# A LayerNorm whose mean and gain are applied by VectorE in one operation and whose 1/sqrt(variance) is applied afterwards by ScalarE

**Profiler page.** How to read it: one execution, slowest core, us unless ns; L and a number is a source line. 1 busy time by engine, 2 the same in 40 slices (tenths; PEclk the granted TensorE clock), 3 DMA queues, 4 the chain that set the end, 5 groups by cost and what they waited for, 6 DMA issues and landing times.

```text
span 2903.6 us, 55270 instructions; the slowest of 8 cores (2887.5 to 2903.6 us)
## 1 busy us (share of the span) xinstructions
PE 2701.7 (93%) x20688; PEld 1929.9 (66%) x20688; DVE 1554.0 (54%) x2738; ACT 735.0 (25%) x1719; POOL 426.7 (15%) x444
## 2 busy tenths in 40 slices
PE   4988997999999999999879999989999999999993
PEld 3655586667767867866744445866786686686683
DVE  1476646454455355355664765546535535544566
ACT  2633303521121022022135331152202202202212
POOL 3300004300110010010262000241001001001005
PEclk8999999999999999999989999999999999999997
DMA  9633270643543543543776325444354344344332
GB/s 145 128 49 59 45 160 16 126 74 61 96 75 60 95 73 57 97 74 60 127 189 124 59 45 107 105 94 86 62 89 80 62 85 84 64 80 87 65 61 116
DMA packets 81557, 248.23 MB, mean 85 GB/s; under 512 B 7442, under 2 KB 36242, under 8 KB 76178
## 3 DMA queue, kind: packets, MB, share of 16 engines
q0 software_dynamic: 60048, 199.95, 41.5%
q1 hardware_dynamic: 21252, 44.74, 4.7%
HBM read 427.81 MB, written 16.78 MB: 153 GB/s over the span
## 4 chain that ended last, share of the span: by engine, by line
PE 78%; DVE 7%; issue 5%; ACT 5%; DMA 3%; POOL 1%; DVEq 0%; POOLq 0%; another core or an unknown queue 0%; ACTq 0%
PE ps L405 52%; PE ps L551 16%; PE ps L519 5%; PE ps L541 2%; ACT arena L595 2%; DMA arena<-x 1%; DVE arena L789 1%; ACT arena L577 1%; DMA arena<-w_in 1%; DVE arena L739 1%; DVE arena L838 1%; DVE ps L737 1%; ACT arena L566 1%; DVE arena L783 1%; ACT arena L673 1%
## 5 line engine op out<-in xcount | busy, mean ns | idle before, releaser
L405 PE MATMUL ps<-arena 128*128 128x342 bf16 (+4 forms) x11232 | 1727.4, 315 | 53.4 <-DMA arena<-x 37.1
L405 PEld LDWEIGHTS ps<-arena 128*128 128x128 bf16 x11232 | 1084.4, 98 | 674.3 <-issue 79.1
L551 PE MATMUL ps<-arena 128*128 128x256 bf16 x4928 | 550.6, 275 | 32.7 <-DVE arena L914 24.9
L551 PEld LDWEIGHTS ps<-arena 128*128 128x128 bf16 x4928 | 485.2, 99 | 97.9 <-issue 38.0
L624 ACT ACTIVATE arena<-ps 128x342 f32<-128x342 f32 x528 | 237.9, 453 | 1209.1 <-PE ps L405 1209.0
L889 DVE TENSOR_SCALAR arena<-arena 128x1024 f32<-128x1024 f32 x176 | 132.0, 750 | 545.0 <-ACT arena L624 544.3
L914 DVE TENSOR_TENSOR arena<-arena,ps 128x256 f32<-128x256 f32 x384 | 157.4, 417 | 200.9 <-PE ps L551 186.4
L519 PE MATMUL ps<-arena 128*128 128x256 bf16 (+1 forms) x2176 | 246.3, 276 | 4.1 <-DVE arena L850 2.2
L945 POOL DMA_DIRECT2D arena<-w_up x176 | 116.0, 661 | 905.1 <-PE ps L405 669.8
L519 PEld LDWEIGHTS ps<-arena 128*128 128x128 bf16 (+1 forms) x2176 | 212.6, 98 | 35.7 <-issue 7.3
L895 DVE SCALAR_TENSOR_TENSOR arena<-arena 128x1024 f32<-128x1024 f32 x176 | 226.0, 1284 | 18.8 <-DVE arena L892 0.5
(11 more groups left out here) (73 smaller groups left out, 1247.8 us busy)
## 6 DMA issues: line engine op xcount, KB each, us to landing
arena<-w_up POOLq DMA_DIRECT2D x176, 512.0 KB, 6.8
arena<-w_down POOLq DMA_DIRECT2D x64, 704.0 KB, 7.2
arena<-w_in POOLq DMA_DIRECT2D x68, 512.0 KB, 6.6
arena<-xtm SPq DMA_DIRECT2D x16, 1024.0 KB, 22.3
arena<-w_out POOLq DMA_DIRECT2D x16, 1024.0 KB, 10.7
out<-arena SPq DMA_DIRECT2D x16, 1024.0 KB, 4.1
arena<-ln SPq DMA_DIRECT2D x8, 1024.0 KB, 10.1
arena<-x POOLq DMA_DIRECT2D x8, 512.0 KB, 19.3
```

What stands on the lines that cost most here:

```text
L405: ins = pe.matmul(ps[:, b, 0:n], w[:, kc, :], src[:, kc, t0:t0 + n], start=(kc == 0), stop=(kc == KC - 1))
L551: ins = pe.matmul(ps[:, b, 0:NW], hT[cq][:, r * 128:(r + 1) * 128], w[:, cq, :], start=(cq == 0), stop=(cq == CQ - 1))
```

**Timings so far.**

| | us |
|---|---|
| median of 3 runs | 2903.16 |
| lowest and highest | 2897.17, 3002.02 |
| profiled execution | 2905.09 |
| its span (slowest core) | 2903.6 |
| spans of all cores | 2887.5 to 2903.6 |

**Task.**

```python
def layer_norm(x, g, b):
    xf = x.astype(jnp.float32)
    mu = jnp.mean(xf, axis=-1, keepdims=True)
    var = jnp.mean(jnp.square(xf - mu), axis=-1, keepdims=True)
    y = (xf - mu) * lax.rsqrt(var + LN_EPS) * g.astype(jnp.float32) + b.astype(jnp.float32)
    return y.astype(x.dtype)

def reference(...):
        proj = jnp.einsum("bsd,de->bse", x, w_in[l])
        ...                                       # sliding-window attention and a short gated convolution
        mix = jnp.concatenate([attn, conv], axis=-1)
        y = jnp.einsum("bsm,md->bsd", mix, w_out[l])
        x = layer_norm(DEEPNORM_ALPHA * x + y, ln1_g[l], ln1_b[l])
        u = jnp.einsum("bsd,df->bsf", x, ffn_w_up[l])
        u = causal_depthwise_conv(u, ffn_conv_w[l])
        a, g = jnp.split(u, 2, axis=-1)
        y = jnp.einsum("bsf,fd->bsd", jax.nn.silu(a) * g, ffn_w_down[l])
        x = layer_norm(DEEPNORM_ALPHA * x + y, ln2_g[l], ln2_b[l])
    return x
```

**Patch.** Before, a row was normalised by ScalarE as z * rstd + nmean (nmean = -mean * rstd), and VectorE multiplied by g after that. Now VectorE computes (z - mean) * g in one operation right after `bn_aggr`, without being put off; ScalarE takes the root of variance + eps straight from `mv` (eps as a bias) meanwhile, VectorE forms the reciprocal after its pass, and ScalarE multiplies the row by it. The GpSimd shift now waits for ScalarE. Two small VectorE operations (adding eps, forming nmean) are gone. In LayerNorm 1 the casts follow one row behind instead of two, and the transposes two rows behind instead of three.

```diff
--- before.py
+++ after.py
@@ -201,7 +201,7 @@
         st = ca.get(F32, [NB + 1, ND, 6])
         mv = ca.get(F32, [NB + 1, 2])
         rstd = ca.get(F32, [NB + 1])
-        nmean = ca.get(F32, [NB + 1])
+        eps = ca.get(F32, [1])
         kc_ = ca.get(BF16, [128])
         vc = ca.get(BF16, [128])
         convc = ca.get(F32, [8, 2])
@@ -309,11 +309,13 @@
             rows = ROWS[u]
             order = [("wo", n, r) for n, r in row_tail(rows, 2)]
             after = {}
-            for k in range(2, len(rows) - 2):
-                after["wo", ND - 1, rows[k]] = [("cast", 0, rows[k - 2])] + [("T", 0, rows[k - 3])] * (k > 2)
-            after["wo", 4, rows[-1]] = [("cast", 0, rows[-4]), ("T", 0, rows[-5])]
-            after["wo", 5, rows[-1]] = [("cast", 0, rows[-3])]
-            after["wo", 6, rows[-1]] = [("T", 0, rows[-4])]
+            for k, r in enumerate(rows):
+                after["wo", ND - 1, r] = [("scale", 0, r)]
+                if k < len(rows) - 2:
+                    after["wo", ND - 1, r] = ([("T", 0, rows[k - 2])] * (k > 1) + [("scale", 0, r)]
+                                              + [("cast", 0, rows[k - 1])] * (k > 0))
+            after["wo", 4, rows[-1]] = [("T", 0, rows[-4])]
+            after["wo", 6, rows[-1]] = [("cast", 0, rows[-3])]
             return [x for item in order for x in [item] + after.get(item, [])]
 
         def up_order(u):
@@ -587,13 +589,18 @@
                 act.activation(out=mixT[:, 2 * p:2 * p + 2, q0:q0 + nq], in_=ps[:, b, 0:2 * nq].rearrange("p (a b) -> p a b", a=2),
                                func=AF.Copy).then_inc(free[b], 1)
 
-            def normalise(u, key, r):
+            def root(u, key, r):
                 nr = 2 if r == HALO else 128
-                act.wait_ge(ln_step.s, ln_step.at((key, r, "var")))
-                act.activation(out=rstd[0:nr, r:r + 1], in_=rstd[0:nr, r:r + 1], func=AF.Sqrt).then_inc(sd_ready.s, sd_ready.up((key, r)))
-                act.wait_ge(ln_step.s, ln_step.at((key, r, "nm")))
-                act.activation(out=zrow(r), in_=zrow(r), func=AF.Identity, bias=nmean[0:nr, r:r + 1],
-                               scale=rstd[0:nr, r:r + 1]).then_inc(normed.s, normed.up((key, r)))
+                act.wait_ge(ln_step.s, ln_step.at((key, r, "mv")))
+                act.activation(out=rstd[0:nr, r:r + 1], in_=mv[0:nr, r, 1:2], func=AF.Sqrt, bias=eps[0:nr, :]).then_inc(
+                    sd_ready.s, sd_ready.up((key, r)))
+
+            def scale(u, key, r):
+                nr = 2 if r == HALO else 128
+                act.wait_ge(ln_step.s, ln_step.at((key, r, "rs")))
+                act.wait_ge(scaled.s, scaled.at((key, r)))
+                act.activation(out=zrow(r), in_=zrow(r), func=AF.Copy, scale=rstd[0:nr, r:r + 1]).then_inc(
+                    normed.s, normed.up((key, r)))
 
             def row_cast(u, r):
                 k = ROWS[u].index(r)
@@ -627,6 +634,7 @@
                     act.activation(out=acc_a, in_=acc_a, func=AF.Silu).then_inc(silu_done.s, silu_done.up((u, ch)))
 
             act.wait_ge(const_in[3].s, 16)
+            act.wait_ge(set_up.s, set_up.at("eps"))
             for u in range(NU):
                 for kind, j, t in first_order(u):
                     if kind == "k":
@@ -681,7 +689,9 @@
                     act.activation(out=x1T[:, :, 0:2], in_=x1c, func=AF.Copy).then_inc(x1_halo.s, x1_halo.up(u))
                 for kind, n, r in out_order(u):
                     if kind == "wo" and n == ND - 1:
-                        normalise(u, (u, 1), r)
+                        root(u, (u, 1), r)
+                    elif kind == "scale":
+                        scale(u, (u, 1), r)
                     elif kind == "cast":
                         row_cast(u, r)
                     elif kind == "T":
@@ -703,7 +713,8 @@
                             up(u, ch, t)
                 for n, r in down_order(u, FQ - 1):
                     if n == ND - 1:
-                        normalise(u, (u, 2), r)
+                        root(u, (u, 2), r)
+                        scale(u, (u, 2), r)
 
         @block.vector
         def _(dve):
@@ -774,19 +785,14 @@
                 dve.wait_ge(ln_step.s, ln_step.at((key, r, "bn", ND - 1)))
                 dve.bn_aggr(out=mv[0:nr, r, :], in_=st[0:nr, r, :, :].rearrange("p a b -> p (a b)")).then_inc(
                     ln_step.s, ln_step.up((key, r, "mv")))
+
+            def gain(u, key, r):
+                nr = 2 if r == HALO else 128
                 dve.wait_ge(ln_step.s, ln_step.at((key, r, "mv")))
-                dve.tensor_scalar(out=rstd[0:nr, r:r + 1], in0=mv[0:nr, r, 1:2], scalar1=1e-5, scalar2=None, op0=ALU.add).then_inc(
-                    ln_step.s, ln_step.up((key, r, "var")))
+                dve.scalar_tensor_tensor(out=zrow(r), in0=zrow(r), scalar=mv[0:nr, r, 0:1], in1=ln_g[0:nr, :], op0=ALU.subtract,
+                                         op1=ALU.mult).then_inc(scaled.s, scaled.up((key, r)))
                 dve.wait_ge(sd_ready.s, sd_ready.at((key, r)))
                 dve.reciprocal(out=rstd[0:nr, r:r + 1], in_=rstd[0:nr, r:r + 1]).then_inc(ln_step.s, ln_step.up((key, r, "rs")))
-                dve.wait_ge(ln_step.s, ln_step.at((key, r, "rs")))
-                dve.scalar_tensor_tensor(out=nmean[0:nr, r:r + 1], in0=mv[0:nr, r, 0:1], scalar=-1.0, in1=rstd[0:nr, r:r + 1],
-                                         op0=ALU.mult, op1=ALU.mult).then_inc(ln_step.s, ln_step.up((key, r, "nm")))
-
-            def gain(u, key, r):
-                nr = 2 if r == HALO else 128
-                dve.wait_ge(normed.s, normed.at((key, r)))
-                dve.tensor_tensor(out=zrow(r), in0=zrow(r), in1=ln_g[0:nr, :], op=ALU.mult).then_inc(scaled.s, scaled.up((key, r)))
 
             def statistics(u, key, r, n, group):
                 nr = 2 if r == HALO else 128
@@ -794,6 +800,7 @@
                 dve.bn_stats(out=st[0:nr, r, n, :], in_=zrow(r)[:, n * NW:(n + 1) * NW]).then_inc(
                     ln_step.s, ln_step.up((key, r, "bn", n)))
 
+            dve.memset(eps, 1e-5).then_inc(set_up.s, set_up.up("eps"))
             dve.memset(krot[:, 0:126], 0.0)
             dve.memset(xT[:, :, 0:126], 0.0).then_inc(set_up.s, set_up.up("xzero"))
             for u in range(NU):
@@ -854,7 +861,7 @@
                     dve.wait_ge(zh_in.s, zh_in.at(u))
                 for i in range(2):
                     dve.wait_ge(lnp_in[i].s, lnp_in[i].at((u, 1)))
-                key, waiting = (u, 1), []
+                key = (u, 1)
                 for kind, n, r in out_order(u):
                     if kind != "wo":
                         continue
@@ -867,15 +874,9 @@
                     dve.scalar_tensor_tensor(out=zs, in0=src, scalar=c.alpha, in1=ps[0:nr, b, 0:NW], op0=ALU.mult,
                                              op1=ALU.add).then_inc(free[b], 1)
                     statistics(u, key, r, n, (u, "wo", n, r))
-                    if n == 4:
-                        for k in waiting:
-                            gain(u, key, k)
-                        waiting = []
                     if n == ND - 1:
                         moments(u, key, r)
-                        waiting.append(r)
-                for r in waiting:
-                    gain(u, key, r)
+                        gain(u, key, r)
                 for q in range(FQ):
                     for cq in range(CQ):
                         ch = q * CQ + cq
@@ -902,7 +903,7 @@
                     if q == FQ - 1:
                         for i in range(2):
                             dve.wait_ge(lnp_in[i].s, lnp_in[i].at((u, 2)))
-                    key, waiting = (u, 2), []
+                    key = (u, 2)
                     for n, r in down_order(u, q):
                         b = landed(dve, (u, "dn", q, n, r))
                         zs = z[:, r, n * NW:(n + 1) * NW]
@@ -961,7 +956,7 @@
             def shift(u, key, r, group):
                 nr = 2 if r == HALO else 128
                 feed(group)
-                pool.wait_ge(scaled.s, scaled.at((key, r)))
+                pool.wait_ge(normed.s, normed.at((key, r)))
                 pool.tensor_tensor(out=zrow(r), in0=zrow(r), in1=ln_b[0:nr, :], op=ALU.add).then_inc(shifted.s, shifted.up((key, r)))
 
             for t, weights_first in enumerate((1, 2, 1, 1)):
```

**Estimate beforehand.** TensorE (busy 93%) was taken to fill most of 2903.6 us, so only the four LayerNorm stages could gain: tail 13 + middle LayerNorm 2 9 + LayerNorms 1 7 = 29, 2903 - 29 = 2874 us, 2858 to 2893 in 8 of 10.

**Effect.** Change in run time: -1.1%.

| | before | after |
|---|---|---|
| median, us | 2901.91 (4 runs) | 2868.53 (4 runs) |
| lowest, us | 2897.17 | 2865.24 |
| ratio, 95% interval | | 0.9887 [0.9875, 0.9899] |
| spans of the 8 cores, us | 2887.5 to 2903.6 | 2851.4 to 2868.3 |

What follows compares the result with a forecast made beforehand.

Steps and rivals of the forecast that it cites:

- The forecast that VectorE binds the tail and that the fused pass frees it: Last LayerNorm: period falls from 9.26 to about 7.1 us, 2.1 us less for each of six rows, 13 us.
- The reading of what the old period was made of: Tail, 9.26 us a row: VectorE's additions and statistics 3.4, gain 2.29, small operations; rest waiting for root, negated mean, 2.10 us pass.
- The last row's own chain shrinks by under 1 us: End of the tail: the last row's fused pass, scale, shift and store together get shorter by under 1 us.
- The middle LayerNorm 2: LayerNorm 2 between the units: TensorE's waits for banks, put at 24.9 us in all, give back 9 us.
- The two LayerNorms 1: TensorE waits 31.0 us for ScalarE's casts; faster rows and transposes one row earlier give back perhaps 7 us.
- The forecast's strongest way to the slower side: ScalarE's in-order scale delays casts and copies, TensorE stalls 2 us for each of 15 rows; time ends near 2920 us.

**Why the prediction was right, and where its steps were off.**

**The main cause.** The kernel became 33.4 us faster (2901.91 to 2868.53 us, ratio 0.9887 [0.9875, 0.9899]; 32.1 us with the one run of 3002.02 us before left out) because VectorE, which sets the pace at which LayerNorm rows leave, no longer waits within a row for ScalarE and, through it, for GpSimd. In the last LayerNorm a row took 9.26 us before and takes 6.55 after, and that stage gave 17.9 us of the 36.5 by which the mean span fell. The 2.71 us of a row come apart by runs: giving the negated mean's operation one SBUF tensor in place of two, in the kernel before, takes the period to 8.77 (0.49); going from there to the fused pass, with nothing of the root hidden and the shift cut to 2 columns, takes it to 6.79 (1.98, of which 1.38 is VectorE's idle time ahead of the old gain; the rest is put down to the two small operations and their gaps, which no run takes apart); hiding the root and the reciprocal behind the pass takes it to 6.40 (0.39); and the full shift adds 0.15 again.

**The forecast that VectorE binds the tail and that the fused pass frees it** was right, and sized low. It had a new period of 7.1 us, from tiles of 3.4, a pass of 2.6 (twice the 1.284 us of the same operation on 1024 columns) and 1.1 for the rest. Measured: tiles 3.4, pass 2.34 when nothing holds it (1024 more columns cost 1.06 us, so about 0.23 of the 1.284 us, an estimate, is paid once per instruction, and doubling counted it twice), 0.66 for the rest, 0.15 held. The term was 2.1 us a row for six rows, 13 us; it was 2.7 in the steady rows, and two row steps ahead of them gained more (9.77 to 6.40 us and 11.00 to 6.55): from the first row's moments to the last row's, core 1 took 61.60 us before and 42.99 after.

**The reading of what the old period was made of** missed a member. It named waits for the root, the negated mean and ScalarE's pass, but not GpSimd, whose shift closed the ring of 9.25 us by holding the operation that forms the negated mean. That operation handles one number per partition; it took from 0.15 to 4.90 us because it reads two SBUF tensors and GpSimd's shift was running. With one tensor and a scalar operand it took 0.20 to 0.22 us every time, and this edit alone made the four LayerNorm stages of the kernel before 12.8 us shorter, 6.3 us of it in the first LayerNorm 1, more than the whole change gave there (5.4).

**"The last row's own chain shrinks by under 1 us"** failed. From the last row's moments to the end core 1 took 16.1 us before and takes 16.7 after. The steps from the moments to where the shift could start did shrink, from 6.7 to 5.2 us (core 1 before, core 0 after), but the shift and the fused pass exclude each other: a shift of 4.48 us lasts 6.55, the whole period, when a pass of the tail falls into it. The shifts therefore run behind, and the last one starts at 2858.9 us, 2.1 us after its row's scale ended (2856.82, core 0). With the shift cut to 2 columns the tail is 7.4 us shorter, 4.3 of it the last shift's own work.

**The middle LayerNorm 2** was put at 9 us, out of 24.9 us that TensorE waits for banks, and gave 8.0. The size came near, but not by the forecast's sum. Of the 24.9 us only 12.9 lie here, and of these 9.8 went (core 1, 12.9 to 3.1); the other 12.0 lie in the tail, whose gain the forecast counts by rows. Against that, TensorE waited longer for the next unit's `w_in` (core 1 8.3 to 13.8 us, core 0 6.6 to 18.8, core 3 6.8 to 15.3), a term that the forecast did not have: GpSimd issues those loads behind its shifts, and five shifts, held by the passes, fill 32.4 us without a gap before the first four of them. With the shift cut to 2 columns this wait was 6.9 us (core 1) and the stage 10.5 us shorter; how much of that is the wait was not isolated.

**The two LayerNorms 1** were put at 7 us and gave 8.0, but half of the reason was wrong. The forecast credited the transposes placed a row earlier. With casts and transposes put back in their old places, the fused pass kept, the two stages gave 12.3 us in place of 8.0 and the kernel took 2859.52 us, 0.9868 of the time before; with only the new places and the old arithmetic they lost 5.2, and the kernel took 1.0020 [0.9999, 1.0041] of the time before. So the new places cost 4 to 5 us, nearly all in unit 1. The forecast's strongest way to the slower side, ScalarE's order making TensorE wait for transposes, was thus real, with a size of 4 us in all and not 2 us a row. Which wait it goes through exactly was not isolated; TensorE waited 11.9 us for casts in that stage with the new places and 8.2 with the old ones.

**What the forecast did not see** is how near the change was to giving nothing; that it did not is luck, as far as the forecast goes. The fused pass has two SBUF tensors, as the old gain had. In the tail of the kernel after it begins 0.3 us before a shift ends (2825.94 and 2826.25), is held for about 0.15 us, and goes ahead of the next shift. With the reciprocal put ahead of it the pass begins 0.5 us later in its row, meets the previous row's shift 2.2 us after its start and is held for 2.1 us each time: period 8.88 us, mean span 2908.8 us, 14 us slower than before the change. With the shift cut to 2 columns the same order ran at 6.79 us a row. The order "pass first, reciprocal behind it" is therefore worth 50 us here (2908.8 against 2858.7). With the shift cut to 2 columns in both it is still worth 22 (2849.3 against 2827.2): 0.4 us in each steady row and 1.7 in the first row of a stage, where ScalarE's table load of 1.28 us is hidden as well; the rest of the 22 was not taken apart. So rather more than half of the 50 us is the shift's hold. And even in the kernel after the shift is not free: with 2 columns in place of 2048 the mean span fell by 31.5 us (2858.7 to 2827.2). How the first rows bring each kernel into its rhythm was not isolated. The Trainium skill, "SBUF — State Buffer", section "SBUF: two separate sides", says that GpSimd and a VectorE operation with two SBUF inputs share a pair of ports under an exclusive lock, which the first comer holds for its whole instruction. The trace agrees: a 2.33 us pass that began 2.22 us into a shift of 4.50 us ended 2.15 us after it, and the shift was not longer for it. Who comes first can't be read off the starts alone, though. In the tail a pass that began 0.32 to 0.36 us before a shift's end went ahead of the next shift, in 2.47 to 2.51 us; in the first LayerNorm 1 one that began 0.31 or 0.32 us before it was overtaken by the next shift and took 6.93 or 6.94 (cores 0, 1 and 3). What decides there was not isolated.

**What to carry to other kernels.**

When an operation on one number per partition takes 0.7 us in one place and 0.15 in another, look at what GpSimd does at that time: count the SBUF tensors that the VectorE operation reads, and give it a scalar operand in place of the second. In a loop over rows that passes through three engines, write down the ring that closes (here shift, pass, gain and their gaps, 9.25 us) before summing up one engine's own work; a change is worth what it takes out of the ring. And put a long two-tensor pass where the other engine's long operation has not started yet: the same instructions in another order cost 50 us here, about 28 of it by the hold and 22 by waits that had been hidden. An engine that issues loads between its own operations delays them when those are held. Moving consumers (casts, transposes) closer behind their producers is a separate edit, to be measured alone.

**What the runs showed of the hardware.**

- The hold works in both directions and on operations of any size: a 128x1 operation stood up to 4.90 us, a 128x2048 pass took up to 6.94 us against 2.34, a shift up to 6.61 against 4.48.
- The time of being held is inside the instruction's own record, as busy time, not as idle time before it. In the rows of 8.88 us the profile showed VectorE idle for 0.49 us.
- VectorE's additions of a tile from PSUM to SBUF (0.40 us) and its statistics with one SBUF tensor (0.43 us) took the same beside a running shift as without one.
- The same operation took 1.284 us on 1024 columns and 2.34 on 2048.
